# MLP second product by seven block products, with weight blocks summed on VectorE

**Trace summary.** One profiled execution on the slowest core, in us unless ns is written; L12 is line 12 of the kernel. 1 busy time (PEld: TensorE's weight loads), 2 busy tenths in 40 slices (PEclk: granted clock), 3 DMA queues, 4 the chain that ended last, 5 costly groups with the idle time before them and its releaser, 6 DMA issues.

```text
span 970.1 us, 11463 instructions
## 1 busy us (share of the span) xinstructions
PE 952.8 (98%) x4791; PEld 785.8 (81%) x4791; DVE 533.0 (55%) x598; ACT 334.1 (34%) x437; POOL 35.8 (4%) x70
## 2 busy tenths in 40 slices
PE   8889999999999999999999999999999999999997
PEld 6658888888888888889888888988888888888886
DVE  6786564554455456696765645765455324533444
ACT  6654431332242133354223224452133114313322
POOL 3002000010010001000101000000000000000000
PEclk9999999999999999999999999999999999999999
DMA  9996354453345434324657331354323332233201
GB/s 313 350 353 231 125 200 145 155 182 133 130 157 185 141 130 174 109 88 152 204 179 258 131 111 42 100 197 171 141 87 108 112 105 87 87 97 121 86 22 66
DMA packets 80587, 144.66 MB, mean 149 GB/s; under 512 B 3950, under 2 KB 33746, under 8 KB 80536
## 3 DMA queue, kind: packets, MB, share of 16 engines
q1 hardware_dynamic: 78376, 139.52, 42.9%
q0 software_dynamic: 2160, 4.41, 1.3%
HBM read 141.79 MB, written 2.13 MB: 148 GB/s over the span
## 4 chain that ended last, share of the span: by engine, by line
PE 93%; DVE 3%; DMA 2%; ACT 1%; issue 1%; POOL 0%; DVEq 0%; POOLq 0%
PE ps L416 30%; PE ps L418 30%; PE ps L417 30%; PE ps L612 1%; DMA raw<-in_ada_w_dram 1%; DMA raw<-in_ffn_w_dram 1%; PE ps L527 1%; DVE w_parts L1081 1%; PE ps L619 0%; PE ps L690 0%; PE ps L647 0%; PE ps L445 0%; PE ps L638 0%; DVE y L1151 0%; DVE xs L1371 0%
## 5 line engine op out<-in xcount | busy, mean ns | idle before, releaser
L1081 DVE TENSOR_TENSOR w_parts<-raw,w_parts 128x2048 fp32r<-128x2048 f32 x81 | 185.6, 2292 | 258.7 <-ACT w_parts L837 258.6
L416 PE MATMUL ps<-in_hi,w_parts 128*128 128x512 f32 (+1 forms) x784 | 290.0, 370 | 0.9 <-DVE in_lo L1162 0.5
L837 ACT ACTIVATE w_parts<-raw 128x2048 fp32r<-128x2048 f32 x81 | 154.7, 1911 | 388.5 <-PE ps L418 386.3
L417 PE MATMUL ps<-in_lo,w_parts 128*128 128x512 f32 (+1 forms) x784 | 288.0, 367 | 0.0
L418 PE MATMUL ps<-in_hi,w_parts 128*128 128x512 f32 (+1 forms) x784 | 288.0, 367 | 0.0
L416 PE MATMUL ps<-w_parts,mid_hi 128*128 128x512 f32 x576 | 224.4, 390 | 0.0
L418 PE MATMUL ps<-w_parts,mid_lo 128*128 128x512 f32 x576 | 224.1, 389 | 0.0
L417 PE MATMUL ps<-w_parts,mid_hi 128*128 128x512 f32 x576 | 224.1, 389 | 0.0
L416 PEld LDWEIGHTS ps<-in_hi,w_parts 128*128 128x128 f32 x784 | 147.8, 188 | 29.5 <-issue 3.3
L418 PEld LDWEIGHTS ps<-in_hi,w_parts 128*128 128x128 f32 x784 | 147.8, 188 | 24.4
L417 PEld LDWEIGHTS ps<-in_lo,w_parts 128*128 128x128 f32 x784 | 147.8, 189 | 24.0
(11 more groups left out here) (154 smaller groups left out, 459.0 us busy)
## 6 DMA issues: line engine op xcount, KB each, us to landing
raw<-in_ffn_w_dram SPq DMA_DIRECT2D x64, 1024.0 KB, 5.3
ada_raw<-in_ada_w_dram SPq DMA_DIRECT2D x56, 512.0 KB, 5.5
raw<-in_conv_in_w_dram SPq DMA_DIRECT2D x16, 512.0 KB, 5.2
raw<-in_ada_w_dram SPq DMA_DIRECT2D x4, 1024.0 KB, 11.2
ada_sum<-in_ada_w_dram SPq DMA_DIRECT2D x4, 1024.0 KB, 12.4
win<-in_ada_w_dram SPq DMA_DIRECT2D x4, 1024.0 KB, 11.8
raw<-in_conv_in_w_dram SPq DMA_DIRECT2D x4, 1024.0 KB, 5.5
raw<-in_conv_out_w_dram SPq DMA_DIRECT2D x4, 1024.0 KB, 5.5
```

The source lines that it names most:

```text
L416: nc.tensor.matmul(o, hi, b_hi, start=start, stop=False)
L417: nc.tensor.matmul(o, hi, b_lo, start=False, stop=False)
L837: nc.scalar.activation(w_hi[:, u % W_SLOTS, :], raw[:, u % RAW_SLOTS, :], ACT.Copy).then_inc(w_hi_ready, 1)
L1081: nc.vector.tensor_tensor(w_lo[:, u % W_SLOTS, :], raw[:, u % RAW_SLOTS, :], w_hi[:, u % W_SLOTS, :].bitcast(F32), ALU.subtract).then_inc( ...
```

**Starting point.**

| what | before |
|---|---|
| time, median of 3 runs | 973.09 us (973.07 to 976.22) |
| span of the profiled execution | 970.1 us |
| TensorE matmul busy (PE) | 952.8 us, 98%, 4791 matmuls |
| VectorE busy (DVE) | 533.0 us, 55% |
| ScalarE busy (ACT) | 334.1 us, 34% |
| HBM read and written | 141.79 MB and 2.13 MB, 148 GB/s over the span |
| chain of work that ended last | PE 93%, DVE 3%, DMA 2% |
| granted TensorE clock, 40 slices | 9 tenths or more in each |

**Computes.**

```python
def modulate(h, shift, scale):
    return h * (1.0 + scale) + shift

def sqrelu_mlp(h, w1, w2):
    return jnp.square(jax.nn.relu(h @ w1)) @ w2

for i in range(DEPTH):          # 2 layers
    ...
    x = x + gt_m * rms_norm(y, norm_g[i, 1])
    hf = modulate(rms_norm(x, norm_g[i, 2]), sh_f, sc_f)
    x = x + gt_f * rms_norm(sqrelu_mlp(hf, ffn_w1[i], ffn_w2[i]), norm_g[i, 3])
```

**Modification.** In the first three quarters of both MLPs the second product (512 tokens x 1024 hidden x 1024 outputs) is no longer eight block products of 256 tokens x 512 hidden x 512 outputs (two by two by two), but seven. The blocks of hidden activations are combined by VectorE (`operand_sum`), and split by ScalarE and VectorE (`operand_hi`, `operand_lo`). For four of the seven, the weight block is the sum of the block that stands in `raw` and one that is loaded into the low half of the `w_parts` slot where its low part will stand (`load_part`); VectorE adds them in `raw` (`add_part`), and the split follows. A product may add onto the bank of an earlier one (`CHAIN_BEFORE`), after VectorE has read that one (`read_seven`) into its place in `y`. The sums of rows of later modulations move to the units of the first product. A changed quarter has eleven units (four and seven); the last quarter of each MLP keeps eight.

```diff
+A11, A12, R, Q_, N, S, A22 = range(SEVEN)
+CHAIN = ("x", "z", "y", "y", "x", "x", "x")
+CHAIN_BEFORE = (None, None, None, R, A11, N, S)
+TARGET = ((0, 0, 1), (0, 0, 1), (1, 1, -1), (0, 1, -1), (0, 1, -1), (1, 1, -1), (1, 0, 1))
+TARGET_NEW = (A11, R, Q_, A22)
+PART = ((0, 0, False), (1, 0, False), (0, 1, True), (1, 1, False), (1, 1, True), (0, 1, True), (1, 0, True))
...
+            w_part = sb("w_part", [P, W_SLOTS, 2, UK * UN], F32, early)
...
+        a11, a21, a12, a22 = (ops_sum[:, i] for i in range(4))
+        n_sum, r_sum, q_sum = a11, a21, a12
+        HI = (ops_hi[:, 0], ops_hi[:, 2], r_hi[:, :, :], ops_hi[:, 1], ops_hi[:, 0], ops_hi[:, 2], ops_hi[:, 3])
+        LO = (ops_hi[:, 1], ops_hi[:, 3], ops_lo[:, 1], ops_lo[:, 2], ops_lo[:, 0], s_lo[:, :, :], ops_lo[:, 3])
+        FULL = (a11, a12, r_sum, q_sum, n_sum, s_sum[:, :, :], a22)
...
+            def load_part(u):
+                wait_unit(sp, u - W_SLOTS)
+                part = w_part[:, u % W_SLOTS, 1, :].rearrange("p (k n) -> p k n", k=UK)
+                sp.dma_start(part, seven_part(u)).then_inc(part_in[u % W_SLOTS], 16)
+            def load_seven(u):
+                sp.wait_ge(w_lo_ready, u - 1)
+                sp.dma_start(raw_cols(u), seven_part(u)).then_inc(raw_in[u % RAW_SLOTS], 16)
...
-            def tok_pair(u, p, free, need):
-                need_weights(u)
-                for k in range(UK):
-                    need(k)
-                    for t in range(NT):
-                        if k == 0:
-                            free(t)
-                            row_taken(u, t)
-                        last = tok_products(u, k, t, p, k, k == 0, False)
-                last.then_inc(unit_done, 1)
-                need_weights(u + 1)
-                need(2 * UK - 1)
-                for t in range(NT):
-                    for k in range(UK):
-                        last = tok_products(u + 1, k, t, p, UK + k, False, k == UK - 1)
-                    last.then_inc(bank_done, 1)
...
+            def seven_products(layer, q):
+                for s in range(SEVEN):
+                    u = quarter_unit(layer, q) + 4 + s
+                    need_weights(u)
+                    pe.wait_ge(op_lo, op_value(layer, q, s))
+                    for t in range(2):
+                        if CHAIN_BEFORE[s] is not None:
+                            pe.wait_ge(y_sum, read_value(layer, q, CHAIN_BEFORE[s], t))
+                        else:
+                            pe.wait_ge(relu_done, hid(layer, q, {A11: 0, A12: 2, R: 4}[s] + t) + 1)
+                        if (s, t) == (A12, 1):
+                            row_taken(quarter_unit(layer, q) + 4, 3)
+                        for k in range(UK):
+                            last = three(seven_bank(layer, q, s, t), HI[s][:, k, toks(t)], LO[s][:, k, toks(t)],
+                                         w_hi[:, u % W_SLOTS, k * UN:(k + 1) * UN], w_lo[:, u % W_SLOTS, k * UN:(k + 1) * UN],
+                                         CHAIN_BEFORE[s] is None and k == 0, k == UK - 1, CHAIN_BEFORE[s] is not None)
+                        last.then_inc(bank_done, 1)
...
-                        tok_pair(u + 4, p + 2, taken(0), need)
-                        tok_pair(u + 6, p + 3, taken(1), need)
+                        feat_pair(u, p, first_read)
+                        feat_pair(u + 2, p + 1, second_read, next_free=taken(0))
+                    if q < SEVEN_QUARTERS:
+                        seven_products(layer, q)
...
-                p = FFN_P[layer] + q * 4 + k
+                p = first_pair_of(layer, q) + k
                 for m in range(4):
                     n = 4 * k + m
                     i = hid(layer, q, n)
                     act.wait_ge(bank_done, done_value(p, m))
-                    wait_pos(act, hid_lo, i - 1)
-                    nc.scalar.activation(work[:, n % 2, :], bank(p, m), ACT.Relu).then_inc(relu_done, 1)
-                    act.wait_ge(relu_done, i + 1)
-                    nc.scalar.activation(mid_hi[:, n, :], work[:, n % 2, :], ACT.Square).then_inc(hid_hi, 1)
+                    if q < SEVEN_QUARTERS:
+                        wait_pos(act, op_made, made(layer, q, n) - 2)
+                        nc.scalar.activation(work[:, n % 2, :], bank(p, m), ACT.Relu).then_inc(relu_done, 1)
+                        act.wait_ge(relu_done, i + 1)
+                        nc.scalar.activation(ops_sum[:, 2 * k:2 * k + 2, m, :], work[:, n % 2, :].rearrange("p (i t) -> p i t", i=2), ACT.Square).then_inc(op_made, 1)
...
+            def operand_hi(layer, q, s):
+                if s == A11:
+                    act.wait_ge(op_made, made(layer, q, 3))
+                elif s in (A12, A22):
+                    act.wait_ge(op_made, made(layer, q, 7))
+                else:
+                    act.wait_ge(op_sum, sum_value(layer, q, s))
+                if s in (Q_, N):
+                    act.wait_ge(bank_done, seven_done(layer, q, A11, 1))
+                elif s in (S, A22):
+                    act.wait_ge(bank_done, seven_done(layer, q, A12, 1))
+                nc.scalar.activation(HI[s], FULL[s], ACT.Copy).then_inc(op_hi, 1)
+            def seven_hi(layer, q):
+                u = quarter_unit(layer, q) + 4
+                operand_hi(layer, q, A12)
+                operand_hi(layer, q, R)
+                split_hi(u + 2)
+                split_hi(u + 3)
+                operand_hi(layer, q, Q_)
+                operand_hi(layer, q, N)
+                split_hi(u + 4)
+                operand_hi(layer, q, S)
+                operand_hi(layer, q, A22)
+                for s in range(5, SEVEN + 2):
+                    split_hi(u + s)
...
+            def operand_sum(layer, q, s):
+                i = sum_value(layer, q, s)
+                if s == S:
+                    dve.wait_ge(op_made, made(layer, q, 3))
+                    nc.vector.tensor_tensor(s_sum[:, :, :], a11, a21, ALU.subtract).then_inc(op_sum, 1)
+                elif s == R:
+                    dve.wait_ge(op_made, made(layer, q, 7))
+                    dve.wait_ge(op_sum, i - 1)
+                    nc.vector.tensor_tensor(r_sum, a22, a21, ALU.subtract).then_inc(op_sum, 1)
+                elif s == N:
+                    dve.wait_ge(op_lo, op_value(layer, q, A11))
+                    dve.wait_ge(op_sum, i - 1)
+                    nc.vector.scalar_tensor_tensor(out=n_sum, in0=a11, scalar=-1.0, in1=r_sum, op0=ALU.mult, op1=ALU.subtract).then_inc(op_sum, 1)
+                else:
+                    dve.wait_ge(op_lo, op_value(layer, q, A12))
+                    dve.wait_ge(op_sum, i - 1)
+                    nc.vector.scalar_tensor_tensor(out=q_sum, in0=n_sum, scalar=-1.0, in1=a12, op0=ALU.mult, op1=ALU.subtract).then_inc(op_sum, 1)
+            def operand_lo(layer, q, s):
+                dve.wait_ge(op_hi, op_value(layer, q, s))
+                nc.vector.tensor_tensor(LO[s], FULL[s], HI[s].bitcast(F32), ALU.subtract).then_inc(op_lo, 1)
+            def read_seven(layer, q, s, t):
+                dve.wait_ge(bank_done, seven_done(layer, q, s, t))
+                i, h, sign = TARGET[s]
+                src, to = seven_bank(layer, q, s, t), y_tok[:, 2 * i + t, half(h)]
+                if q == 0 and s in TARGET_NEW:
+                    if sign > 0:
+                        nc.vector.tensor_copy(to, src).then_inc(y_sum, 1)
+                    else:
+                        nc.vector.tensor_scalar(to, src, -1.0, None, ALU.mult).then_inc(y_sum, 1)
+                else:
+                    before = {A11: (q - 1, A12), A12: (q, A11), R: (q - 1, S), Q_: (q - 1, N), N: (q, Q_), S: (q, R), A22: (q - 1, A22)}[s]
+                    dve.wait_ge(y_sum, read_value(layer, *before, t))
+                    nc.vector.tensor_tensor(to, to, src, ALU.add if sign > 0 else ALU.subtract).then_inc(y_sum, 1)
+            def add_part(u):
+                slot = u % W_SLOTS
+                dve.wait_ge(part_in[slot], 16 * sum(added(v) for v in range(slot, u + 1, W_SLOTS)))
+                dve.wait_ge(w_lo_ready, u - 1)
+                to = raw[:, u % RAW_SLOTS, :]
+                nc.vector.tensor_tensor(to, to, w_part[:, slot, 1, :], ALU.add).then_inc(part_added, 1)
+            def seven(layer, q):
+                u = quarter_unit(layer, q) + 4
+                operand_sum(layer, q, R)
+                operand_lo(layer, q, A12)
+                operand_sum(layer, q, N)
+                operand_sum(layer, q, Q_)
+                add_part(u + 2)
+                read_seven(layer, q, A11, 0)
+                step(u)
+                operand_lo(layer, q, R)
+                read_seven(layer, q, A11, 1)
+                step(u + 1)
+                operand_lo(layer, q, Q_)
+                read_seven(layer, q, A12, 0)
+                read_seven(layer, q, A12, 1)
+                add_part(u + 4)
+                operand_lo(layer, q, N)
+                step(u + 2)
+                read_seven(layer, q, R, 0)
```

(169 more changed lines are left out.)

103 lines of the change are left out of this document (67 added, 36 removed).

**After the run.** New time over old: 1.0847, so slower.

| what | before | after |
|---|---|---|
| time, median | 973.74 us (4 runs, 973.07 to 976.22) | 1056.19 us (4 runs, 1056.12 to 1057.03) |
| span of the profiled execution | 970.1 us | 1054.6 us |
| TensorE matmuls in the trace | 4791 | 4647 |
| VectorE busy | 533.0 us | 660.8 us |
| mean granted TensorE clock | 0.999 | 0.956 |

The kernel is slower: ratio 1.0847, 95% interval 1.0832 to 1.0863, or 82.5 us. There are 144 matmuls fewer, 24 in each of six quarters, and yet 13.7 us more in each on average.

A forecast was written before the change was run, and what follows sets the result against it. TensorE was taken to set the pace, held by VectorE's fixed order: 10.8 us more in each of six quarters, 65 us, gave 1038 us; 8 us for slower restarts made it 1046 us, range 1015 to 1076.

The forecast's parts named there:

- 1038 us from waits and matmuls: Six changed second products at 54.3 us instead of 43.5, 10.8 us more each, 65 us in all, before slower restarts.
- The gain, 32.6 us from 144 matmuls fewer: TensorE in a changed quarter: 168 matmuls instead of 192, 38.1 us instead of 43.5; 5.4 us less in each of six.
- The holds' places: TensorE waits before third product (14.4 us, not 10.9), fourth (27.3, not 19.9), sixth's second half (46.1, not 41.2); holds 16.2 us.
- The load of the added block, issued late: Load of 5.3 us before addition, copy and split, issued only when the product three units back has ended.
- I allow 8 us for slower restarts: An estimated 8 us for TensorE's slower restarts after holds; the trace before has no holds of 5 to 7 us.
- The strongest way to the other side: Only the first hold is real, VectorE's backlog hides behind TensorE: 962 us; faster by over 0.5% was given 0.06.

**Why the prediction came out as it did.**

The main cause: the sums of weight blocks on VectorE, with the chain behind each. A changed second product needs four additions of 2.29 us, each followed by ScalarE's copy (1.91 us) and VectorE's split (2.29 us), and operands and bank reads that TensorE waits for stand behind them in VectorE's order. In the order as delivered, leaving the additions and their loads out gives 972.06 instead of 1056.19 us, 84.1 us less. With three bank reads placed earlier and TensorE's idle stretches filled with useless matmuls, so that the clock stays up, the kernel took 1021.42 us; with the reads early and without the additions and their loads, 943.94 us, 77.5 us less. VectorE's amount of work alone is not the limit: in the kernel of 1021.42 us it was busy 40.3 of the 51.0 us of a second product. What each link of the chain costs, and whether an order of VectorE with no read behind an addition would hide more, stays open.

The forecast was 1046 us, within 1015 to 1076, made up of 1038 us from waits and matmuls and 8 us for a slower clock behind the waits. A hold is a stretch in which TensorE waits.

- **The gain, 32.6 us from 144 matmuls fewer:** borne out, but only where the additions are left out and the reads are early. There the kernel took 28.4 us less than before; five of its six second products took 38.1 us, as forecast, and the first 41.5.
- **The holds' places:** right in mechanism and close in time in the second product that was followed through. The third product was forecast 14.4 us after the first one's start and came at 14.0; the fourth at 27.3 and came at 26.3; the second half of the sixth at 46.1 and came at 47.0. The waits themselves came to 12.1 us where 16.2 were forecast; the slow matmuls behind them, 7.5 us more in this second product, took up the difference and more. Each product began within 0.2 us of the end of the VectorE step that it waited for. That the fourth product waits because its bank read stands behind a later block's addition and split was also shown by moving three reads alone: there the fourth product follows the third without a hold, and the kernel took 1030.43 us, 25.8 us less.
- **The load of the added block, issued late:** it was put ahead of the chain of addition, copy and split, and it is a minor part. Taking it away and keeping the additions gave 1043.6 us, 12.6 us less.
- **The step that failed, "I allow 8 us for slower restarts":** the size was off. With the same waits filled with useless matmuls the mean clock was 0.999 instead of 0.956 and the kernel took 1034.4 us, 21.8 us less, so the slower clock cost at least 2.7 times what was allowed. The 1038 us that the sum gave ahead of this term is close to that kernel's time; its being 3.6 us too high made the miss smaller. The term was set without a row. The runs show in its place matmuls every 0.43 us instead of 0.2265 us behind 16 of the 18 waits of 2.99 us and more in the six second products, and a chain that passes the delay on: the fourth product took 8.2 us from its start to the fifth's instead of 5.4, the last block's load starts at its end, and so the sixth's second half came at 47.0, where with the clock kept up its read was done at 44.2; that half then took 5.3 us instead of 2.7. The slow matmuls of the third product cost nothing, since the fourth started at 26.3 either way.
- **The strongest way to the other side, 962 us with VectorE's backlog hidden behind TensorE:** did not come about. All three forecast holds appeared, 3.0, 4.9 and 4.2 us. The backlog was hidden only in the kernel without the additions and with the reads early, where VectorE has 31.5 us of work in a second product of 38.1 us.

On the price of an addition: VectorE took 2288 ns for 2048 float32 elements per partition in each of 24 additions. The Trainium skill, VectorE: DVE Perf Modes, section on the perf-mode tier table, gives a two-operand tensor operation in float32 only the basic rate; its section on the fixed extra latency of trn2 has (N+151)/0.96, which is 2291 ns for 2048. The trace agrees with it.

**What to carry to other kernels.**

Fewer matmuls pay only if the engine that makes their operands keeps up: follow its work through the stage, in its fixed order and with its own waits, before counting what TensorE saves. Where products accumulate on one another's banks, a bank read is on TensorE's path and should not stand behind a load, an addition and a split for a later block; here three reads moved ahead of such steps were worth 25.8 us. Price each hold of some microseconds twice, once for the wait and once for slow matmuls that may follow it, above all where the next load waits for that product's end.

**What the runs showed of the hardware.**

The cost of the slow restart was not expected at this size. In the kernel with the change, waits of 3.0, 4.9 and 4.2 us in one second product were each followed by stretches at half clock, and the matmuls there started every 0.43 us; with TensorE kept busy in the same holds the mean clock was 0.999 instead of 0.956 and the kernel 21.8 us faster, although it did 354 matmuls more. A hold of the same length need not have the same result. In the kernel with the change the third product of another second product also waited 3.0 us and then ran at a clock of 1.00 (first row below). With the additions left out, each of the six second products has a hold of 3.0 to 3.4 us ahead of the fourth product: in four of them slow matmuls followed, and in two none; of the five with no other hold, two took 41.4 us and three 42.9 to 44.3. In the kernel with the reads moved early a wait of 3.0 us was followed by 5.7 us at 1.00, and one of 3.8 us by 3.3 us at 0.50 (second and third row). TensorE's columns are length, PE busy and matmuls, granted clock, DMA share, GB/s.

```profile
718.40:724.00 5.60, 5.60 (x24) 1.00 0.25 98
...
331.00:336.70 5.70, 5.46 (x24) 1.00 0.29 113
...
353.70:357.00 3.30, 3.27 (x8) 0.50 0.43 166
```

The Trainium skill, TensorE: Matmul & The Clock Gate, section on the clock gate, names two states of the clock, 1.2 GHz when idle and 2.4 GHz when busy. The stretches at 0.50 and 1.00 agree with it.
